# Norms of a hybrid decoder layer: sums of squares by adds and fewer products, the grouped norm's sums ahead of attention

### What does this kernel compute?

```python
h = rms_norm(x, lw['norm_mix_w'])                       # norm 0
z, xbc, dt_raw, q, k, v, gate_ssm, gate_attn = split_in_proj(h @ lw['w_in'])
...
y = y.reshape(bsz, l, SSM_D_INNER) * jax.nn.silu(z.astype(f32))
yg = y.reshape(bsz, l, SSM_N_GROUPS, SSM_D_INNER // SSM_N_GROUPS)
yg = yg * lax.rsqrt(jnp.mean(yg * yg, axis=-1, keepdims=True) + NORM_EPS)     # grouped norm
y = (yg.reshape(bsz, l, SSM_D_INNER) * lw['ssm_norm_w'].astype(f32)).astype(z.dtype)
y_ssm = y @ lw['w_ssm_out']
...
y_attn = o @ lw['w_attn_out']
merged = jax.nn.sigmoid(gate_ssm) * y_ssm + jax.nn.sigmoid(gate_attn) * y_attn
x = x + merged @ lw['w_out']
x = x + peer_ffn(rms_norm(x, lw['norm_ffn_w']), ...)     # norm 1
y_prompt = rms_norm(yp, norm_final_w)                    # last norm
```

### What does the change do?

Full norms: the eight squares get a buffer each; VectorE adds squares 0 to 6 into one tile while they come (`add_square`), and only that tile and square 7 are multiplied with ones, 4 products instead of 16. The main part of each tile of h is now made by ScalarE (`norm_high`), the rest by VectorE. A one-element root (`touch`) goes to ScalarE ahead of the squares of each full norm.

Grouped norm: ScalarE squares the tiles between the rope swaps of the query stage, GpSimd adds the two of each group into `SQG`, and ahead of the third attention unit's scores TensorE sums all eight groups in 32 products of 144 tokens, with `PICK`, a matrix whose one column of ones puts group g on row g. One root and one reciprocal are taken on that small tile; it goes to DRAM, and each group's row comes back by DMA on all 128 partitions (`RB`). The sums between the output products, the roots and the eight reciprocals there are gone.

```diff
--- before.py
+++ after.py
...
@@ -692,8 +698,14 @@
                         decay_sample(2 * g + 2 + w)
                     low(Idx(N_Z + 4 + 2 * g))
 
-            low(Idx(N_QKV + 2))
-            with pool.Fori((N_QKV + 3) // 2, N_GU // 2) as i:
+            for k in range(2, 4):
+                low(Idx(N_QKV + k))
+            for g in range(NG):
+                low(Idx(N_QKV + 4 + g))
+                pool.wait_ge(zsq_ready, 2 * g + 2)
+                pool.tensor_tensor(SQG[:, g, :], SQG[:, g, :], TMP[g % 2][:, :], ALU.add).then_inc(zsq_added, 1)
+            low(Idx(N_QKV + 4 + NG))
+            with pool.Fori((N_QKV + 5 + NG) // 2, N_GU // 2) as i:
                 for k in range(2):
                     low(Idx(k, i, 2))
             for k in range(3):
...
@@ -754,17 +766,14 @@
                         if k == KD - 1:
                             mm.then_inc(tile_done, 1)
 
-            def square_sum(count, buf, start=False, stop=False):
-                pe.wait_ge(sq_ready, count + 1)
-                for h in range(2):
-                    mm = pe.matmul(PS[4 + h][:, 0:HT], ONES[:, :], SQ[buf][:, h * HT:(h + 1) * HT],
-                                   start=start, stop=stop)
-                mm.then_inc(sq_used, 1)
-
             def square_sums(turn):
 
-                for k in range(KD):
-                    square_sum(turn * KD + k, k % 2, start=k == 0, stop=k == KD - 1)
+                for k, landed, value in ((KD - 2, sq_added, (turn + 1) * (KD - 2)), (KD - 1, sq_ready, (turn + 1) * KD)):
+                    pe.wait_ge(landed, value)
+                    for h in range(2):
+                        mm = pe.matmul(PS[4 + h][:, 0:HT], ONES[:, :], SQ[:, k, h * HT:(h + 1) * HT],
+                                       start=k == KD - 2, stop=k == KD - 1)
+                mm.then_inc(squares_summed, 1)
 
             pe.wait_ge(setup, 1)
             square_sums(0)
@@ -1103,6 +1112,12 @@
             scores(0)
             pe.wait_ge(ga_used, 2 * GS_E + 1)
             scores(1)
+            pe.wait_ge(zsq_added, NG)
+            for g in range(NG):
+                for c in range(4):
+                    mm = pe.matmul(PS[7][32 * c:32 * c + 32, HT:HT + T4], PICK[:, NG - g:NG - g + 32],
+                                   SQG[:, g, c * T4:(c + 1) * T4], start=g == 0, stop=g == NG - 1)
+            mm.then_inc(squares_summed, 1)
             gate_half(GA_AT + 1)
             scores(2)
             for u in range(UA):
@@ -1115,29 +1130,12 @@
 
 
             pe.wait_ge(sc_used, UA)
-            def group_sums(g, first=False):
-                pe.wait_ge(zsq_ready, g * 2 + 2)
-                if not first:
-                    pe.wait_ge(zstd, g)
-                for k in range(2):
-                    for h in range(2):
-                        mm = pe.matmul(PS[4 + h][:, 0:HT], ONES[:, :], SQZ[k][:, h * HT:(h + 1) * HT],
-                                       start=k == 0, stop=k == 1)
-                    mm.then_inc(zsq_used, 1)
-
-            group_sums(0, first=True)
             pe.wait_ge(o_done, UNITS // 2 + SB // 2)
             for k in range(2):
                 project(Idx(N_ATT + k), Idx(P_ATT + k), OH, OL)
-                group_sums(k + 1)
-            with pe.Fori(1, KD // 2 - 1) as i:
+            with pe.Fori(1, KD // 2) as i:
                 for k in range(2):
                     project(Idx(N_ATT + k, i, 2), Idx(P_ATT + k, i, 2), OH, OL)
-                    group_sums(i * 2 + (k + 1))
-            for k in range(2):
-                project(Idx(N_ATT + KD - 2 + k), Idx(P_ATT + KD - 2 + k), OH, OL)
-                if k == 0:
-                    group_sums(KD - 1)
 
 
             for m in range(GS_B):
@@ -1158,12 +1156,10 @@
 
             project(Idx(N_OUT), Idx(P_OUT), MH, ML, parts=merged)
             project(Idx(N_OUT + 1), Idx(P_OUT + 1), MH, ML)
-            square_sum(KD, 0, start=True)
             with pe.Fori(1, KD // 2) as i:
                 for k in range(2):
                     project(Idx(N_OUT + k, i, 2), Idx(P_OUT + k, i, 2), MH, ML)
-                    square_sum(i * 2 + (KD - 1 + k), 1 - k)
-            square_sum(2 * KD - 1, 1, stop=True)
+            square_sums(1)
 
 
             def key_scores(h, k, p, first=False):
...
@@ -1350,16 +1346,24 @@
                 for k in range(KD):
                     if before:
                         before(k)
-                    if k >= 2:
-                        act.wait_ge(sq_used, turn * KD + k - 1)
-                    act.activation(SQ[k % 2][:, :], src[:, k, :], ACT.Square).then_inc(sq_ready, 1)
+                    act.activation(SQ[:, k, :], src[:, k, :], ACT.Square).then_inc(sq_ready, 1)
                 if behind:
                     behind()
-                act.wait_ge(sq_used, (turn + 1) * KD)
+                act.wait_ge(squares_summed, 2 * turn + 1)
                 for h in range(2):
                     ins = act.activation(TMP[0][:, h * HT:(h + 1) * HT], PS[4 + h][:, 0:HT], ACT.Sqrt,
                                          bias=Q[:, Q_EPS:Q_EPS + 1], scale=1.0 / D)
                 ins.then_inc(std_ready, 1)
+
+            def norm_high(turn):
+
+                for k in range(KD):
+                    act.wait_ge(hn_ready, turn * KD + k + 1)
+                    act.activation(HH[:, k, :], TMP[k % 2][:, :], ACT.Copy).then_inc(hh_ready, 1)
+
+            def touch():
+
+                act.activation(TOUCH[:, :], ONES[:, 0:1], ACT.Sqrt)
 
             act.dma_start(Q[:, :], params).then_inc(small_in, 16)
             act.dma_start(CIN[:, :, :, :], conv_in.rearrange("p (c b j) -> p c b j", c=CX, b=SB))\
@@ -1389,9 +1393,12 @@
                     high(Idx(k), lag=0)
                 act.wait_ge(small_in, 64)
 
+            act.wait_ge(setup, 1)
+            touch()
             norm(0, X, piece, first_highs)
             act.dma_start(kw_s[:, 0:WIN - SL, :], kc[:, SL:WIN, :]).then_inc(stored, 16)
             act.dma_start(vw_s[:, 0:WIN - SL, :], vc[:, SL:WIN, :]).then_inc(stored, 16)
+            norm_high(0)
 
 
             high(Idx(2))
...
@@ -1562,9 +1569,21 @@
                 act.wait_ge(s0_moved[w], 64)
             act.dma_start(AM[:, :, :], amask.rearrange("p (s t) -> p s t", s=2)).then_inc(x_mask_in, 16)
             act.dma_start(SM[:, :, :], smask.rearrange("p (s t) -> p s t", s=SB)).then_inc(x_mask_in, 16)
-            with act.Fori(1, 5) as i:
+            def z_squares(i, k):
+                if not isinstance(i, int):
+                    act.wait_ge(zsq_added, i * 2 + (k - 3))
+                for j in range(2):
+                    dst = TMP[k][:, :] if j else at(SQG, i * 2 + (k - 2))
+                    act.activation(dst, at(UX, i * 4 + (2 * k + j - 4)), ACT.Square).then_inc(zsq_ready, 1)
+
+            act.wait_ge(yz_ready, CI)
+            for k in range(2):
+                swap(Idx(N_QKV + 2 + k), 2 + k, k)
+                z_squares(1, k)
+            with act.Fori(2, 5) as i:
                 for k in range(2):
                     swap(Idx(N_QKV + k, i, 2), i * 2 + k, k)
+                    z_squares(i, k)
             for k in range(2):
                 n = Idx(N_QKV + 10 + k)
                 high(plus(n, 2))
@@ -1600,6 +1619,10 @@
                 m, h = divmod(u - GA_AT, 2)
                 act.wait_ge((ga_half, tile_done)[h], (GS_E + m, N_GT + m)[h] + 1)
                 act.wait_ge(ga_out[h], 16 * (GS_E + m))
+                if u == UA - 3:
+                    act.wait_ge(squares_summed, 2)
+                    act.activation(ZINV[:, :], PS[7][:, HT:HT + T4], ACT.Sqrt, bias=Q[:, Q_EPS:Q_EPS + 1],
+                                   scale=float(NG) / INNER).then_inc(std_ready, 1)
                 cut = RINV[:, h * HT:(h + 1) * HT]
                 act.activation(cut, PS[3 if u == GA_AT else 7][:, 0:HT], ACT.Copy).then_inc(ga_used, 1)
                 act.wait_ge(ga_used, 2 * GS_E + u - GA_AT + 1)
@@ -1638,22 +1661,15 @@
                 for k in range(1, tiles):
                     high(plus(n, 2 + k))
 
-            def z_square(g, k, first=False):
-                if not first:
-                    act.wait_ge(zsq_used, g * 2 + (k - 1))
-                act.activation(SQZ[k][:, :], at(UX, g * 2 + k), ACT.Square).then_inc(zsq_ready, 1)
-
-            def z_std(g, first=False):
-                act.wait_ge(zsq_used, g * 2 + 2)
-                if not first:
-                    act.wait_ge(y_scaled, g)
-                for h in range(2):
-                    ins = act.activation(RINV[:, h * HT:(h + 1) * HT], PS[4 + h][:, 0:HT], ACT.Sqrt,
-                                         bias=Q[:, Q_EPS:Q_EPS + 1], scale=float(NG) / INNER)
-                ins.then_inc(zstd, 1)
-
+            def rinv_back(g, k):
+
+                act.dma_start(RB[k][:, :], zinv_dram[g:g + 1, :].to_broadcast([P, T]) if isinstance(g, int) else
+                              zinv_dram[bass.ds(g, 1), :].to_broadcast([P, T])).then_inc(bcast_in[k], 16)
+
+            act.wait_ge(rinv_ready, 1)
```

(117 more changed lines are left out.)

### Where does the old version spend its time?

The page is one execution under the profiler, slowest core; times in us unless marked ns, Lnnn a source line. Parts: engine busy times, 40 slices in busy tenths (PEclk is TensorE's granted clock), DMA queues, the critical chain, the costliest instruction groups (busy, mean ns, idle before and its releaser), DMA issues.

```text
span 2508.1 us, 44964 instructions
## 1 busy us (share of the span) xinstructions
PE 2405.5 (96%) x15016; PEld 2230.3 (89%) x15016; DVE 1792.4 (71%) x3445; ACT 1077.3 (43%) x2049; POOL 875.4 (35%) x504
## 2 busy tenths in 40 slices
PE   7999779999999999899999999999999999999997
PEld 6999659999788999799989899899899999999996
DVE  6655784553965722487999888788669888887887
ACT  3544773335644411233333787778432222222222
POOL 1333364443111333243455534444423222212221
PEclk9999999999998999999999999999999999999998
DMA  3222345432222323133444788889999999999994
GB/s 142 75 84 76 105 122 178 150 124 87 85 67 71 96 90 121 52 122 118 145 149 147 265 327 321 313 327 366 345 321 331 313 313 308 313 307 311 310 310 147
DMA packets 271272, 498.46 MB, mean 199 GB/s; under 512 B 138000, under 2 KB 176912, under 8 KB 270096
## 3 DMA queue, kind: packets, MB, share of 16 engines
q1 hardware_dynamic: 71472, 228.49, 27.1%
q10 hardware_dynamic: 162816, 134.23, 16.4%
q0 software_dynamic: 36864, 134.23, 15.5%
HBM read 421.13 MB, written 76.93 MB: 199 GB/s over the span
## 4 chain that ended last, share of the span: by engine, by line
PE 56%; issue 23%; DVE 12%; POOL 4%; ACT 3%; DMA 2%; ACTq 1%; DVEq 0%; POOLq 0%; SPq 0%
PE ps L1295 24%; PE ps L1190 12%; PE ps L732 9%; PE ps L917 5%; POOL wlo L631 4%; PE ps L1260 3%; DVE onehot_pick L2432 1%; DVE seg L2046 1%; PE ps L885 1%; DMA raw<-wt 1%; DVE expert_parts L2438 1%; DVE onehot_pick L2435 1%; PE ps L900 1%; ACT whi L1380 1%; ACT rinv L1789 1%
## 5 line engine op out<-in xcount | busy, mean ns | idle before, releaser
L1380 ACT ACTIVATE whi<-raw 128x1024 fp32r<-128x1024 f32 x373 | 394.3, 1058 | 1055.3 <-PE ps L1295 453.4
L631 POOL TENSOR_TENSOR wlo<-raw,whi 128x1024 fp32r<-128x1024 f32 x177 | 439.5, 2484 | 820.9 <-ACT whi L1380 820.9
L1190 PE MATMUL ps<-h_hi,whi 128*128 128x448 f32 x1024 | 381.5, 373 | 3.9 <-DVE wlo L2493 3.4
L1190 PE MATMUL ps<-h_lo,whi 128*128 128x448 f32 x1024 | 375.4, 367 | 0.0
L1190 PE MATMUL ps<-h_hi,wlo 128*128 128x448 f32 x1024 | 375.3, 366 | 0.0
L1295 PE MATMUL ps<-act_hi,whi 128*128 128x448 f32 x1000 | 365.2, 365 | 0.0
L1295 PE MATMUL ps<-act_lo,whi 128*128 128x448 f32 x1000 | 365.2, 365 | 0.0
L1295 PE MATMUL ps<-act_hi,wlo 128*128 128x448 f32 x1000 | 365.2, 365 | 0.0
L2493 DVE TENSOR_TENSOR wlo<-raw,whi 128x1024 fp32r<-128x1024 f32 x196 | 240.2, 1225 | 165.3 <-ACT whi L1380 150.4
L642 POOL DMA_INDIRECT row<-pv,row_idx x128 | 155.0, 1211 | 477.0 <-DVE row_acc L2521 453.3
L642 POOL DMA_INDIRECT row<-pu,row_idx x128 | 185.0, 1445 | 249.5 <-DVE row L2484 229.3
(11 more groups left out here) (344 smaller groups left out, 4786.2 us busy)
## 6 DMA issues: line engine op xcount, KB each, us to landing
raw<-wt SPq DMA_DIRECT2D x245, 512.0 KB
raw<-pv SPq DMA_DIRECT2D x128, 512.0 KB
activations<-tmp ACTq DMA_DIRECT2D x128, 224.0 KB
gates_dense<-g_block ACTq DMA_DIRECT2D x7, 4096.0 KB
g_tile<-gates_dense ACTq DMA_DIRECT2D x128, 224.0 KB
gelu<-activations ACTq DMA_DIRECT2D x128, 224.0 KB
a_cum_rows<-decay_sums SPq DMA_DIRECT2D x32, 256.0 KB, 3.2
state_s<-s_in SPq DMA_DIRECT2D x16, 512.0 KB, 5.8
```

The costliest lines, as they stand in the source:

```text
L631: pool.tensor_tensor(lo, raw[n.par][:, :], hi.bitcast(F32), ALU.subtract).then_inc(split_ready, 1)
L1190: mm = pe.matmul(PS[2 * p.par][:, 0:DT], w[slot][:, k, :], x[:, k, 0:DT], start=k == 0 and w is whi and x is HH, stop=k == KD - 1 and w is ...
L1380: act.activation(whi[slot][:, :, :].rearrange("p k c -> p (k c)"), raw[slot][:, :], ACT.Copy)\
```

### How fast was the old version?

| | us |
|---|---|
| median of 3 runs | 2506.63 |
| lowest to highest | 2501.52 to 2513.96 |
| time of the profiled execution | 2509.86 |
| its span in the profile | 2508.1 |

### What was expected?

TensorE was taken to bound the kernel nearly everywhere (96% busy). The terms -19 + 6 - 8.5 - 6 - 1 gave -28.5 us, rounded down to -26 for new waits: 2481 us, range 2469 to 2495.

### Did it help?

Run time went down by 1.0%.

| | before | after |
|---|---|---|
| median, us | 2510.3 (4 runs) | 2481.62 (4 runs) |
| lowest to highest | 2501.52 to 2523.72 | 2480.41 to 2488.43 |
| span in the profile | 2508.1 | 2478.6 |

The ratio of after to before is 0.990, 95% interval 0.9868 to 0.9932: the kernel is 1.0% faster. The predicted 2481 us is the measured one, but two traces show that several of its terms were not: their errors cancelled, and that the total hit within 1 us is luck.

The account below looks back on a forecast made before the run.

Parts of the forecast that it names:

- Attention output: Grouped norm between the output products: removing TensorE's passes with ones, its wait for squares and VectorE's reciprocals saves 19 us.
- Sums moved ahead of the attention units: Ahead of the third attention unit: 64 passes of 144 columns cost about 9 us, counted as +6 us given gaps.
- Last projection's sums: Second norm: seven of eight sums leave the output stage, about 1.1 us each, and one comes back: -6 us.
- First norm: Squares no longer wait for buffers, a table load goes and steps get shorter: -6 us.
- Tiles of h: Second norm: with the copy on ScalarE, VectorE's step per tile falls from 2.01 to about 1.6 us: -2.5 us.
- Last norm: At the last full norm, the table load moves early: -1 us.
- The 2.5 us taken off for new waits: Whole kernel: the summed gain of 28.5 us was rounded down to 26 for new waits in fixed queues.

### Why the prediction came out right, and which of its steps did not

The main cause of the measured 29 us lies in the attention output, where the grouped norm was done group by group between eight output products: TensorE's passes with ones left that stage, and with them VectorE's reciprocals, which would have held it at its old length. The stage shrank from 65.7 to 52.8 us, and another 5.1 us went ahead of its first product, where TensorE had waited 1.9 us for squares and then summed the first group for 3.3. Together 18.0 us, of 29.5 between the spans.

**Attention output, said -19 us: TensorE's passes and its wait for squares, with VectorE's reciprocals gone too.** Size and mechanism were right (-18.0). The passes with ones were busy for 18.4 us, and a reciprocal of all 576 tokens took 3.74 us per group; before, TensorE was at 20.00 and VectorE at 18.96 of 20 us. What the prediction did not price is either cut by itself. With the passes alone put back, the changed kernel took 2497.9 us instead of 2481.6. With the reciprocals alone put back it took 2498.8 us, and TensorE then waited 14.2 us for VectorE to take its tiles. From the last raw gate product to the first Mamba product the kernel before took 75.6 us and the changed one 57.6, but 72.8 with the passes back and 76.3 with the reciprocals back: by these runs, removing only one of the two loads would have won about 3 us or nothing of the 18.0. The DMA that now repeats the rows on all partitions costs nothing: VectorE waits 6.0 us for the first rows, but the first output product was already running.

**Sums moved ahead of the attention units, said +6 us.** This term was mis-sized: the moved sums cost about 2 us. The 64 passes of 144 columns were put at about 9 us, by half the columns of a full pass. They took 2.17 us. Each uses 32 columns of weights and writes another quarter of the partitions than its neighbour, and such passes ran beside each other: with the loops exchanged, so that eight products in a row wrote the same quarter, the same 64 passes took 6.65 us, and the stage up to that product 4.5 us more. (Neighbours then also add to the same sums, which the run does not set apart.) The Trainium skill, "TensorE: Matmul & The Clock Gate", section "The mechanism", says that each tile of 32 by 32 of the array can hold its own weights and compute its own slice of the output, and that such tiles overlap. With that the trace agrees, 6.65 against 2.17 us being a factor of 3.1. Waits covered little of the 2.17 us: ahead of the first unit's turned weights TensorE had stood 2.38 us for VectorE, now 0.29, but 1.55 us for ScalarE came new right behind:

```profile
635.59 1.09 PE L1062 MATMUL ps<-consts_sb,scores 128*128 128x128 f32 x8 [2.38 <-DVE scores L2210]
```

```profile
632.38 1.09 PE L1071 MATMUL ps<-consts_sb,scores 128*128 128x128 f32 x8 [0.29 <-DVE scores L2247]
...
636.09 1.08 PE L1098 MATMUL ps<-p_turned,v_tok 128*64 128x256 f32 x8 [1.55 <-ACT p_turned L1615]
```

Even so the stage was only 0.4 us longer up to the third unit's product with the values (102.5 us instead of 102.1), and 3.0 us shorter behind it (117.1 instead of 120.1), 2.5 us shorter as a whole. Both go with the clock. Between 625 and 650 us TensorE was granted 0.93 of it before, which is worth at most 1.75 us (7% of 25), and 1.00 after; these are the kernel before and the kernel after:

```profile
625.00:650.00 25.00, 21.48 (x150) 16.37 (x149) 22.43 (x49) 16.94 (x55) 2.61 (x1) 0.93 0.50 153
```

```profile
625.00:650.00 25.00, 21.27 (x208) 16.29 (x206) 23.73 (x47) 16.44 (x56) 2.36 (x1) 1.00 0.42 129
```

The sample units at the stage's end use small products, and there it was granted 0.85 in the last 70 us before and 0.90 in the last 68 after. Three other runs whose units are those of the changed kernel had 0.90, 0.95 and 0.97 and took 219.7, 216.9 and 215.4 us for the stage (219.7 in the changed kernel, 222.2 before). Whether the change itself moves the clock there, one trace of the kernel before can't say.

**Last projection's sums, said -6 us.** Right: the stage, by the first and last start of the same kind of product, fell from 56.2 to 50.5 us, and with all eight squares through TensorE again it was 56.2 us.

**First norm, said -6 us** (squares that no longer wait for buffers, a table load gone, shorter steps for the tiles of h). It gave 2.2, all of it by the time of the root, which began at 17.09 us instead of 19.32. 1.8 us of that is the table load, which before stood between sums and root:

```profile
18.03 1.28 ACT L1360 ACT_TABLE_LOAD   x1
```

The last square was done 3.5 us sooner (12.58 instead of 16.12), but the sums ended only 0.5 us sooner. TensorE had done nothing until 12.94 us, and its eight passes took 4.04 us: at the pace of the lower level of its clock, 1.2 GHz, since a pass lasted 687 ns in the trace there and 404 at full clock in norm 1. (The granted clock is on record only from about 16.7 us on; rows before that read 1.00.) Behind the root nothing was won (26.1 us to the third weight tile in both), for in the products of h the lower clock lasted 6.1 us instead of 3.1. The kernel before and the kernel after (clock is the third number from the right):

```profile
26.30:29.40 3.10, 3.01 (x12) 3.04 (x13) 3.00 (x5) 0.00 (x0) 0.00 (x0) 0.50 0.46 194
29.40:42.30 12.90, 12.36 (x85) 11.21 (x84) 10.58 (x17) 0.79 (x1) 0.00 (x0) 1.00 0.09 34
```

```profile
24.30:30.40 6.10, 6.03 (x25) 6.06 (x26) 5.96 (x9) 2.73 (x4) 0.00 (x0) 0.50 0.47 201
30.40:40.00 9.60, 9.60 (x73) 9.43 (x71) 3.69 (x5) 2.07 (x3) 0.00 (x0) 1.00 0.01 2
```

With all eight squares multiplied again TensorE was busy from 6.08 us on, its sums ended 1.0 us sooner (15.95 us) and norm 0 was done 1.8 us sooner than with the four products. So in this norm fewer products were no gain but a loss, of 1.0 us in the sums; the other 0.8 us are a shorter time at the lower clock behind them (3.6 us), whose cause stays open, as TensorE had stood idle for 7.4 us ahead of it in both.

**Tiles of h, said -2.5 us in norm 1, and part of norm 0.** VectorE's step per tile did fall as forecast, from 2.01 to 1.52 us:

```profile
1011.37 0.76 DVE L1939 TENSOR_TENSOR h_lo<-tmp,h_hi 128x576 fp32r<-128x576 f32 x1
...
1012.89 0.75 DVE L1939 TENSOR_TENSOR h_lo<-tmp,h_hi 128x576 fp32r<-128x576 f32 x1
...
1014.41 0.75 DVE L1939 TENSOR_TENSOR h_lo<-tmp,h_hi 128x576 fp32r<-128x576 f32 x1
```

But TensorE uses each tile of h for twelve products, which at full clock start 0.133 us apart, 1.6 us per tile, and it lags at the start of the stretch at half clock. The faster tiles ran ahead of TensorE and won little: the products of h in norm 1 up to the first key scores took 16.05 us (1012.27 to 1028.32) instead of 16.87 (1043.54 to 1060.41), and norm 1 as a whole 0.6 us less. The early table touch had nothing to win there: in the kernel before, the load (1035.17, 1.28 us) ran beside the last sums.

**Last norm, said -1 us.** Right: from the start of the last expert product to the end it was 21.4 us before (2486.7 to 2508.1) and 20.6 after (2458.0 to 2478.6), and 19.9 to 20.7 in four other runs of the changed norm. The table load of 1.28 us no longer stands ahead of its root.

**The 2.5 us taken off for new waits.** One new wait shows, the 1.55 us for ScalarE in the attention units, about as long as what was saved in the wait ahead of it. Against it, 2.2 us of TensorE's waits in the Mamba output are gone (1.2 of them for GpSimd's part of a weight tile); that stage is 2.1 us shorter, and it was as long as before (131.1 us against 130.1) with VectorE's reciprocals put back, 128.2 with the passes put back. The prediction had not counted it. The part of the expert stage up to its first product with act_hi was 3.1 us longer, and the change does not touch it. Its length in four other runs lay between 800.1 and 803.9 us, against 800.8 before and 803.9 after, so that is its own spread.

In sum: said -19 and got -18.0; said +6 for the moved sums and got about +2, in a stage that was 2.5 us shorter because its clock, which nobody had forecast, was higher; said -6, -6, -2.5 and -1 and got -5.7, -2.2, -0.6 and -0.8; said +2.5 for waits and got -2.1; and -1.0, +3.1 and +0.3 in what lies between. The forecast took 26 us off a median of 2506.6 us, and 28.7 came off 2510.3. That the total is right is luck: the moved sums were 4 us cheaper than said, the clock of their stage gave some 4.5 us more, and together that is about what the two norms (5.7 us) and the untouched expert stage (3.1 us) fell short.

### What carries over to other kernels?

Where a stage's two busiest engines are both near full (here 20.00 and 18.96 of 20 us), price what each would need without the change's cut, and expect the gain only down to the second one; a change pays there when it takes from both. Many small sums of one kind are cheap on TensorE if neighbouring products write different quarters of the partitions. Products that only wait for data are not always a cost at the start of a kernel: taking them away can leave TensorE at its lower clock for those that remain.

### What did the hardware show that was not expected?

- 64 float32 passes of 128x32 weights and 144 columns took 2.17 us when neighbours wrote different quarters of the partitions, 6.65 us when they wrote the same one.
- Eight passes of 288 columns took 4.04 us at the pace of the lower clock at the start of the kernel, while the last four sums before norm 1, at full clock, took 1.24 us.
- The granted clock in the last 64 to 70 us of the attention units lay between 0.85 and 0.98 from run to run, while TensorE was busy all the time, and that stage's length went with it by some 4 us (215.4 to 219.7 us for the same instructions). The 3,000 products of the last expert stage took 607.4 us in five traces and 619.4 in a sixth, at a granted clock of 1.00 in all. A single time of a kernel with such stages can't show an effect of 4 us: the run with the exchanged loops had 4.5 us more on TensorE and took 2476.26 us, less than any of the four runs without them (2480.41 to 2488.43).
